# Value tiles that end one after the other, two weight blocks in space used once, and two bias loads and four query silus issued later

## The chip, the cores and the metric

One Trainium2 chip, all 8 cores. Every core runs the same program on its own 128 tokens of the sequence (with the tokens ahead of them, zero where there are none); the cores exchange nothing. The metric is the device time in microseconds (us) of the slowest core. PE is the engine of the matmuls, DVE the vector engine, ACT the scalar engine, POOL GpSimd, and SP only issues transfers.

## The reference

One layer, cut to what the change touches:

```python
h = rmsnorm(x, g_mix)
proj = h @ w_in                    # q|k|v of mixer A, q|k|v of mixer B, z, beta, decay, gates a|b
y_a = chunked_band_attention(q_a, k_a, v_a, rel_bias)    # 8 heads, 9 chunks of 64 keys, bias per head
c = silu(causal_depthwise_conv(conv_in, conv_w))         # q_b, k_b, v_b
o_b = gated_delta_rule(q_b, k_b, v_b, g, beta)           # WY form, scan over chunks
y_b = rmsnorm(o_b, w_onorm) * silu(z)
merged = sigmoid(gate_a) * (y_a @ w_a) + sigmoid(gate_b) * (y_b @ w_b)
x = x + merged @ w_out
x = x + (silu(gu[..., :D_FF]) * gu[..., D_FF:]) @ w_down  # gu = rmsnorm(x) @ w_gate_up
x = x + sigmoid(rmsnorm(x) @ w_ple_gate) * (p @ w_ple_proj)
return rmsnorm(x, g_final)
```

## The kernel before

**Weights.** All weights come as 136 blocks of 128x1024 float32 (512 KB). A block goes through three hands. SP loads it into a raw slot (`raw0`, `raw1`, ...; L742). ACT rounds it to the matmul type (`make_hi`, L637). DVE makes the remainder (`make_lo`, L641), which counts the semaphore `lo_made` up; with that the raw slot is free again. PE multiplies with both parts in three passes. "hi n" and "lo n" below are these two operations for block n. SP's queue is in order (`RAW_ORDER`): a load that waits holds back all loads behind it.

**Raw slots.** Blocks 0 to 23 pass through two slots. For block 24 on (24 to 27 are the gate z, 28 to 43 the four halves of the branch gates) nine more slots are put where older data lay; each is free when a named step of mixer B is over (the inverse spread, the recursion's rounds `tr_ready`, `R_made` 1 to 7, and for the last of them also `kq_ready`, the product of the last keys and the queries). From then on each slot is used again when the lo of its last block is made.

**Order of the work.** Numbered steps set it by hand: `PIECES[step]` lists what PE multiplies in a step, `STAGES[step]` what else every engine does there, and each engine's program runs through the steps. `ENDED[step]` are the jobs whose last piece falls into a step. Steps 21 to 36 are the five value tiles of mixer A (`value`, jobs 24 to 28, blocks 8 to 11), taken two and three at a time, one piece of the contraction each, so that all five end in steps 35 and 36; ACT empties them from PSUM into `va_tok` (L858). Steps 37 to 60 are mixer B's inverse and recursion, with the convolved queries (`conv_q`), the keys and the queries of mixer A between them. `n32`, `u32`, `n64`, `u64` are the four products of a round of the inverse, `vtok` turns a tile of B's values (PE L1706, ACT L973), and needs every value silu. Steps 61 to 66 are z and the first gates (PE L1542), step 67 on is the attention, one head after the other, with the last gates between them, then the branch products (PE L1752).

Values, keys and queries of B pass a silu on ACT (L851). A query's silu waits for DVE's four taps (`finish_query`, L1206 and L1209) and stood two steps behind the step in which its job ends. `cq` is the buffer of that query before its taps.

**Bias.** The attention's bias comes in four loads of two heads (640 KB each), issued from ACT's queue (L1000): `bias` 0 and 1 in the recursion, 2 and 3 together in step 63. DVE adds them to the scores (L1259).

Of the kernel before, what the change touches and what calls it, by code (L numbers as in the profile page):

```python
# [134 lines left out]
_order = [(j, i) for j in range(VALUE_JOBS[0]) for i in range(KT)]  # L137
_order += [(j, i) for i in range(KT) for j in VALUE_JOBS]
_order += [(j, i) for j in range(VALUE_JOBS[-1] + 1, len(JOBS)) for i in range(KT)]
# [28 lines left out]
MORE_AT = tuple(FIRST_LATE + n for n in (4,5,6,9,10,16))  # L168
RAW_SLOT = [n % EARLY_RAW if n < N_WIDE else (n - N_WIDE + EARLY_RAW) % RAW for n in range(MORE_AT[0])]
_in_turn = [(MORE_AT[0] - N_WIDE + EARLY_RAW + s) % RAW for s in range(RAW)]  # L170
for _n in range(MORE_AT[0], N_BLOCKS):
    RAW_SLOT.append(RAW + MORE_AT.index(_n) if _n in MORE_AT else _in_turn.pop(0))
    _in_turn.append(RAW_SLOT[_n])


def raw_slot(n):
    return RAW_SLOT[n]
# [67 lines left out]
def steps_of_pieces():  # L245

    steps = []
    for j in range(FIRST_JOBS, Z_JOB + 1):
        if JOBS[j].kind == "value":
            if j == VALUE_JOBS[0]:  # L250
                for i in range(KT):
                    steps += [[(v, i) for v in VALUE_JOBS[:2]], [(v, i) for v in VALUE_JOBS[2:]]]
        elif JOBS[j].kind in ("key", "z"):
            steps += [[(j, i) for i in range(HALF)], [(j, i) for i in range(HALF, KT)]]
        else:
            steps.append([(j, i) for i in range(KT)])
# [47 lines left out]
def stages():  # L304
# [60 lines left out]
    put(last + 1, "qs")  # L365
    for n, step in enumerate((c0 + 10, c0 + 16, last + 2, last + 2)):
        put(step, "bias", n)
# [10 lines left out]
for _step in range(ATTENTION0):  # L378
    SILU_ORDER += [n for name, n in STAGES[_step] if name == "silu"]
    SILU_ORDER += [JOBS[j].feature for j in (ENDED[_step - 2] if _step > 1 else ()) if JOBS[j].kind == "conv_q"]  # L380
SILUS_OF_V = max(SILU_ORDER.index(f) for f in range(B_HEADS)) + 1
# [23 lines left out]
def raw_order():  # L405


    def freed(n):
        if n < N_WIDE:
            return next(s for s in range(len(PIECES)) if weights_by(s - 1) >= n - EARLY_RAW)  # L410
        t = n - N_WIDE - 1
        return LEVELS0 + 8 if t < 0 else RECURSION0 + 3 * t + (0 if t else 2)

    first = N_WIDE + WIDE_RAW
    return sorted(range(EARLY_RAW, first), key=lambda n: (freed(n), n)) + list(range(first, N_BLOCKS))
# [5 lines left out]
def hybrid_block(nc, x_t, x_own, p_t, blocks, consts_d, params_d, gains_d, bias_d, out_d, gc_rows):  # L421
# [4 lines left out]
    with ctx:  # L426
# [25 lines left out]
        convin = [at(f"convin{n}", [P, PAD + S], f32, 96 * K + 4128 * n) for n in range(2)]  # L452
        cq = at("cq", [P, Q_COLS], f32, 121 * K)
        va_tok = at("va_tok", [P, 5, PAIRS * P], f32, 104 * K)
# [74 lines left out]
        raw += [at(f"raw{EARLY_RAW + s}", [P, 1024], f32, (60 + 4 * s if s else 203) * K) for s in range(WIDE_RAW)]  # L529
        raw += [at(f"raw{RAW + s}", [P, 1024], f32, o * K) for s, o in enumerate((128, 132, 136, 8, 12, 124))]  # L530
        w_early = [[at(f"w{s}_{n}", [P, 1024], f32r, (179 + 8 * s + 4 * n) * K) for n in range(2)] for s in range(EARLY_W)]
# [64 lines left out]
        x_loaded = [sem(f"x_loaded{k}") for k in range(KT)]  # L596
        raw_loaded = [sem(f"raw_loaded{s}") for s in range(RAW + len(MORE_AT))]
        mask_loaded = [sem(f"mask_loaded{s}") for s in range(2)]
# [113 lines left out]
        def _(sp):  # L712
# [6 lines left out]
            for n in RAW_ORDER:  # L719
                last = RAW_BEFORE[n][0]  # L720
                if n in MORE_AT:

                    s = MORE_AT.index(n)
                    if s == 5:
                        sp.wait_ge(yT_ready, 2)
                    else:
                        sp.wait_ge(sc_read, (4, 4, 5, A_HEADS, A_HEADS)[s])
                elif last is None:

                    t = n - N_WIDE - 1  # L730
                    if t < 0:
# [70 lines left out]
        def _(act):  # L802
# [70 lines left out]
            for step in range(ATTENTION0):  # L873
                for j in ended_before(step):
                    if j in VALUE_JOBS[:3]:
                        empty(j)
                for name, n in STAGES[step]:
# [103 lines left out]
                    if name == "kq":  # L981
                        act.wait_ge(kq_ready, 1)
                        log_exp()
                        square_sums(q_ps, oq, ssq)
                        A(ln_q[:, :], ssq[:, :], ACT.Ln, bias=eps_col)
# [15 lines left out]
                    if name == "osum":  # L1001
# [4 lines left out]
                        act.drain()  # L1006
                        A(ro[:, :], ln_o[:, :], ACT.Exp, scale=-0.5).then_inc(o_inv_made, 1)
                ahead.to(weights_by(step))
                for j in ended_before(step - 1) if step else ():
                    if JOBS[j].kind == "conv_q":  # L1010
                        silu(JOBS[j].feature)
                for j in ended_before(step):
                    if EMPTIED_BY_ACT[j] and j not in VALUE_JOBS[:3]:
                        empty(j)
# [143 lines left out]
        def _(dve):  # L1158
# [53 lines left out]
            def empty(j):  # L1212
# [9 lines left out]
                else:  # L1222

                    more = bank_of(j)[:, job.width:2 * job.width]
                    if job.kind == "conv_q":
                        f -= FEATS
                        dst = cq[:, :]
                    else:
                        dst = qa[:, f, :]
# [197 lines left out]

            ahead.to(FIRST_LATE - 1)
            dve.wait_ge(yT_hi, 2)
# [544 lines left out]
```

## Time and profile before

| what | value |
|---|---|
| median of 3 runs (lowest to highest) | 472.43 us (471.36 to 472.45) |
| the profiled execution | 471.43 us |
| span of its slowest core, core 6 | 469.6 us |
| spans of cores 0 to 7 | 468.7, 457.0, 455.7, 466.5, 465.4, 460.8, 469.6, 466.3 us |
| PE busy on core 6 | 434.4 us, 92% |
| DVE, ACT busy | 346.0 us (74%), 292.0 us (62%) |
| moved by DMA | 85.97 MB, mean 183 GB/s |

The profile is of one execution; its rows are those of core 6 unless another core is named. The execution's time is 1.8 us above the span of its slowest core. Busy time says little here, since PE is busy nearly everywhere: a busy PE can run at the lower of its two clocks (1.2 and 2.4 GHz; the granted clock is printed as a share, 1.00 is 2.4 GHz), and what counts is the stretch in which a core falls behind the others.

### The profile page before, as it was taken

To read this page: it belongs to the slowest core of one execution; us is meant where nothing else is said; L and a number is where in the kernel's file an instruction comes from. 1 tells how busy PE (TensorE), PEld (TensorE's weight loads), DVE (VectorE), ACT (ScalarE), POOL (GpSimd) and SP (SyncE) were. 2 spreads that over 40 slices of the span, in tenths; PEclk is the share of its full clock that TensorE was granted. 3 is DMA by queue.
4 is the path that set the end of the run, shared out by engine and by line. 5 is a ranking of instruction groups with operands and counts; after the bars stand their busy time and mean duration, and the time that the engine had idled before them with its cause. 6 is when DMAs were issued, how large, how long until landed. Compare 5 with 4: busy or idle time off the path is not lost.

```text
span 469.6 us, 7375 instructions; the slowest of 8 cores (455.7 to 469.6 us)
## 1 busy us (share of the span) xinstructions
PE 434.4 (92%) x2784; PEld 377.4 (80%) x2784; DVE 346.0 (74%) x508; ACT 292.0 (62%) x493; POOL 37.7 (8%) x46
## 2 busy tenths in 40 slices
PE   2999999999999879999999979998889899999982
PEld 2979999999988769999999746787667688888862
DVE  4966747865888961538659867856898899999785
ACT  5914776557142662735438865667678788687695
POOL 0001205310000691000000000000000000000000
PEclk9998999999999985999999987999999999999998
DMA  7825165541121231064622999669699999999901
GB/s 236 290 68 157 25 112 112 96 63 45 47 89 46 91 136 47 1 225 123 213 91 73 292 347 344 243 210 282 225 279 354 342 334 315 337 335 330 314 7 45
DMA packets 27428, 85.97 MB, mean 183 GB/s; under 512 B 2656, under 2 KB 7040, under 8 KB 27392
## 3 DMA queue, kind: packets, MB, share of 16 engines
q1 hardware_dynamic: 21312, 76.43, 49.4%
q0 software_dynamic: 4736, 4.19, 5.7%
q10 hardware_dynamic: 1344, 4.87, 3.7%
q8 instruction: 22, 0.36, 0.3%
q14 instruction: 14, 0.11, 0.1%
HBM read 84.94 MB, written 0.54 MB: 182 GB/s over the span
## 4 chain that ended last, share of the span: by engine, by line
PE 56%; DVE 21%; ACT 9%; DMA 5%; issue 4%; DVEq 4%; ACTq 1%; SPq 0%
PE acc L1752 12%; PE acc L1556 8%; PE pair_b L1752 6%; DVE kvb L1200 5%; PE one L1593 4%; DMA raw<-blocks 4%; DVE w L641 3%; PE pair_a L1556 3%; PE acc L1542 3%; PE pair_a L1609 2%; DVE Y L1334 2%; DVE solved L1331 2%; ACT gcb L933 2%; PE acc L1550 2%; ACT L809 2%
## 5 line engine op out<-in xcount | busy, mean ns | idle before, releaser
L637 ACT ACTIVATE w<-raw 128x1024 fp32r<-128x1024 f32 x62 | 63.4, 1054 | 25.8 <-DMA raw<-blocks 22.1
L641 DVE TENSOR_TENSOR w<-raw,w 128x1024 fp32r<-128x1024 f32 x62 | 74.0, 1221 | 6.2 <-ACT w L637 6.1
L641 DVE TENSOR_TENSOR wl<-raw,wl 128x1024 fp32r<-128x1024 f32 x54 | 63.4, 1218 | 4.4 <-ACT wl L637 4.3
L1556 PE MATMUL acc<-h_new,w 128*128 128x320 f32 x328 | 58.6, 332 | 0.0
L1556 PEld LDWEIGHTS acc<-h_new,w 128*128 128x128 f32 x328 | 53.6, 205 | 0.1
L637 ACT ACTIVATE wl<-raw 128x1024 fp32r<-128x1024 f32 x54 | 53.3, 1053 | 0.1
L1752 PE MATMUL acc<-wl,hT 128*128 128x512 f32 x192 | 46.8, 393 | 1.3 <-DVE wl L641 1.2
L1752 PEld LDWEIGHTS acc<-wl,hT 128*128 128x128 f32 x192 | 35.5, 188 | 10.1 <-issue 1.8
L1200 DVE SCALAR_TENSOR_TENSOR kvb<-convin,params,kvb 128x1024 f32<-128x1024 f32 x24 | 31.1, 1294 | 3.3 <-ACT kvb L885 1.5
L1556 PE MATMUL pair_a<-h_new,w 128*128 128x320 f32 x184 | 29.3, 309 | 0.0
L809 ACT ACT_TABLE_LOAD x17 | 21.8, 1283 | 9.9 <-DVE kvb L1200 8.3
L1542 PE MATMUL acc<-w,h_new 128*128 128x512 f32 x84 | 24.9, 425 | 3.1 <-ACT gate_sb L865 3.1
L1556 PEld LDWEIGHTS pair_a<-h_new,w 128*128 128x128 f32 x184 | 27.6, 188 | 0.0
L1752 PE MATMUL acc<-w,hT 128*128 128x512 f32 x96 | 23.7, 394 | 0.5 <-DVE w L641 0.5
L1542 PEld LDWEIGHTS acc<-w,h_new 128*128 128x128 f32 x84 | 16.4, 203 | 7.0 <-issue 3.7
L1752 PEld LDWEIGHTS acc<-w,hT 128*128 128x128 f32 x96 | 17.9, 188 | 4.9 <-DVE w L641 0.9
L1752 PE MATMUL pair_b<-wl,hidT 128*128 128x512 f32 x84 | 21.5, 402 | 0.0
L637 ACT ACTIVATE h_new<-raw 128x1024 fp32r<-128x1024 f32 x16 | 16.7, 1053 | 7.1 <-DMA raw<-blocks 4.8
L1542 PE MATMUL acc<-h_new 128*128 128x512 f32 x72 | 19.1, 406 | 0.8 <-ACT z_unit L863 0.8
L641 DVE TENSOR_TENSOR h_new<-raw,h_new 128x1024 fp32r<-128x1024 f32 x16 | 19.2, 1218 | 0.6 <-ACT h_new L637 0.4
L1556 PE MATMUL pair_a<-h_old,w 128*128 128x384 f32 x96 | 18.0, 342 | 0.0
L1556 PE MATMUL acc<-h_old,w 128*128 128x384 f32 x88 | 17.8, 344 | 0.0
(306 smaller groups left out, 859.5 us busy)
## 6 DMA issues: line engine op xcount, KB each, us to landing
raw<-blocks SPq DMA_DIRECT2D x136, 512.0 KB, 11.8
x_sb<-x_t SPq DMA_DIRECT2D x8, 512.0 KB, 10.2
bias<-bias ACTq DMA_DIRECT2D x4, 640.0 KB, 7.4
gcb<-consts POOLq DMA_DIRECT2D x4, 512.0 KB, 5.2
gcb<-gc_rows POOLq DMA_DIRECT2D x4, 512.0 KB, 11.9
gain<-gains ACTq DMA_DIRECT2D x3, 512.0 KB, 9.2
x_res<-x_own ACTq DMA_DIRECT2D x1, 512.0 KB, 6.8
out<-out_sb SPq DMA_DIRECT2D x2, 256.0 KB, 2.2
```

What stands on the lines that cost most here:

```text
L637: nc.scalar.activation(w_part(n, 0), raw_block(n), ACT.Copy).then_inc(hi_made, 1)
L641: nc.vector.tensor_tensor(w_part(n, 1), raw_block(n), w_part(n, 0).bitcast(f32), ALU.subtract).then_inc(lo_made, 1)
L809: nc.scalar.preload_act_table_set(name)
L933: last = A(gcb[n % 2][:, t, :], gcb[n % 2][:, t, :], ACT.Exp, bias=col(c_b, t, n))
L1200: last = STT(dst, moved(buf, s), tap(f, CONV - 1 - s), dst, ALU.mult, ALU.add)
L1331: TTs(step_of, Y[:, n + 1:, n:n + 1].to_broadcast([P, rest, n]), Y[:, n:n + 1, 0:n].to_broadcast([P, rest, n]), ALU.mult)
L1334: TTs(Y[:, n + 1:, 0:n], Y[:, n + 1:, 0:n], step_of, ALU.subtract)
L1542: last = mm(bank_of(j), h_new[:, a, k, own], w_columns(n, b, part), start=(first and a + b == 0), stop=(end and a == 1))
L1550: last = mm(both, w[0], h_new[:, :, k, window(job.tokens)], start=first, stop=end)
L1556: last = mm(bank_of(j)[:, :job.width], w_part(n, a)[:, part * P:(part + 1) * P], h, start=(first and a + b == 0), stop=(end and a == 1))
L1593: last = mm(out[:, h, :], left(h), right(h), start=True, stop=True)
L1752: last = mm(out, x[a][:, k, :], w_columns(n, b, part), start=(begins and i == 0 and a + b == 0), stop=(ends and i == len(pieces) - 1 and a ...
```

## The change

1. **Value tiles.** The first six pieces of the contraction are done as before for all five tiles; the last two are done tile by tile, so that tiles 0 to 4 end in steps 33, 34, 34, 35 and 36. ACT empties tiles 0 to 2 at the end of the step in which they end, tile 3 at the start of step 36 and tile 4 in step 37.
2. **Two blocks used once.** Two raw slots more (`raw17`, `raw18`) lie where the levels of the inverse had their matrices. Blocks 24 and 25 (z) load there when the last round's result is made (`tt_final`). Nothing else uses them. Blocks 26 to 34 take the nine slots, each two blocks later than before, and blocks 35 and 36 the two old ones. Since `oq` and `pT` lie in the same space, ACT waits in the stage `kq` for lo 25. `cq` makes room and gets a drain ahead of it.
3. **Bias.** Load 2 moves from step 63 to 64, load 3 to step 66.
4. **Query silus** stand three steps behind the end of their job instead of two, so that the first of them comes behind the last value silu.
5. **One lo later.** On DVE the lo of block 51 moves behind the remainder of `yT` (mixer A's output, turned), which the products of branch a wait for.

```diff
-_order += [(j, i) for i in range(KT) for j in VALUE_JOBS]
+VALUE_ORDER = [(j, i) for i in range(KT - 2) for j in VALUE_JOBS] + [(j, i) for j in VALUE_JOBS for i in (KT - 2, KT - 1)]
+_order += VALUE_ORDER
...
+ONCE_AT = (N_WIDE, N_WIDE + 1)
+ONCE = RAW + len(MORE_AT)
+RAW_SLOT = [n % EARLY_RAW for n in range(N_WIDE)] + [ONCE + s for s in range(len(ONCE_AT))]
+_in_turn = [(EARLY_RAW + s) % RAW for s in range(RAW)]
+for _n in range(N_WIDE + len(ONCE_AT), N_BLOCKS):
...
-                for i in range(KT):
-                    steps += [[(v, i) for v in VALUE_JOBS[:2]], [(v, i) for v in VALUE_JOBS[2:]]]
+                ends = list(itertools.accumulate([2, 3] * (KT - 2) + [3, 3, 2, 2]))
+                steps += [VALUE_ORDER[a:b] for a, b in zip([0] + ends, ends)]
...
-    for n, step in enumerate((c0 + 10, c0 + 16, last + 2, last + 2)):
+    for n, step in enumerate((c0 + 10, c0 + 16, last + 3, ATTENTION0 - 1)):
         put(step, "bias", n)
...
-        cq = at("cq", [P, Q_COLS], f32, 121 * K)
+        cq = at("cq", [P, Q_COLS], f32, 100.5 * K)
...
-        raw += [at(f"raw{RAW + s}", [P, 1024], f32, o * K) for s, o in enumerate((128, 132, 136, 8, 12, 124))]
+        raw += [at(f"raw{RAW + s}", [P, 1024], f32, o * K) for s, o in enumerate((128, 132, 136, 8, 12, 124, 114, 118))]
...
+                elif n in ONCE_AT:
+                    sp.wait_ge(tt_final, ROUNDS)
                 elif last is None:
 
-                    t = n - N_WIDE - 1
+                    t = raw_slot(n) - EARLY_RAW - 1
...
                 for j in ended_before(step):
-                    if j in VALUE_JOBS[:3]:
+                    if j == VALUE_JOBS[3]:
                         empty(j)
...
                     if name == "kq":
                         act.wait_ge(kq_ready, 1)
                         log_exp()
+                        lo_wait(act, ONCE_AT[-1])
                         square_sums(q_ps, oq, ssq)
...
+                for j in ENDED[step]:
+                    if j in VALUE_JOBS[:3]:
+                        empty(j)
                 ahead.to(weights_by(step))
-                for j in ended_before(step - 1) if step else ():
+                for j in ended_before(step - 2) if step > 1 else ():
                     if JOBS[j].kind == "conv_q":
                         silu(JOBS[j].feature)
...
-            ahead.to(FIRST_LATE - 1)
+            ahead.to(FIRST_LATE - 2)
             dve.wait_ge(yT_hi, 2)
```

How this moves instructions on the engines is shown at three places. The first is ACT around the end of the value tiles; before, it rounds block 14 (`wo`), spreads the inverse (L939), empties tiles 0 to 2, and copies the result of `n32` (L954, L955):

```order
L637 ACTIVATE wo_201<-raw_178 128x1024
L939 ACTIVATE aT_all<-TTc 32x8x32 x4
L858 ACTIVATE va_tok<-acc,rstd_tok 128x512
L858 ACTIVATE va_tok<-one,rstd_tok 128x512
L858 ACTIVATE va_tok<-acc,rstd_tok 128x512
L954 ACTIVATE Ns_87<-pair_a 32x256
L955 ACTIVATE Ns_87<-pair_a 32x256
```

The same place in the changed kernel:

```order
L866 ACTIVATE va_tok<-acc,rstd_tok 128x512
L643 ACTIVATE wo_203<-raw_178 128x1024
L866 ACTIVATE va_tok<-one,rstd_tok 128x512
L866 ACTIVATE va_tok<-acc,rstd_tok 128x512
L947 ACTIVATE aT_all<-TTc 32x8x32 x4
L866 ACTIVATE va_tok<-one,rstd_tok 128x512
L962 ACTIVATE Ns_87<-pair_a 32x256
L963 ACTIVATE Ns_87<-pair_a 32x256
```

Tile 0 is emptied ahead of block 14, and tile 3 has moved ahead of the copies, so that three tiles still stand between block 14 and the copies.

The second place is ACT some 10 us later, around the silus of the last value (`kvb`) and of the first query (`qb`). Before:

```order
L637 ACTIVATE w_0_199<-raw_178 128x1024
L851 ACTIVATE kvb<-kvb 128x8x128
L965 ACTIVATE Ns_88<-pair_b 64x512
L954 ACTIVATE Ns_87<-pair_a 32x256
L955 ACTIVATE Ns_87<-pair_a 32x256
L851 ACTIVATE qb<-qb 128x128
L851 ACTIVATE kvb<-kvb 128x8x128
L968 ACTIVATE aT_all<-pair_b 64x8x64
```

And in the changed kernel:

```order
L643 ACTIVATE w_0_201<-raw_178 128x1024
L859 ACTIVATE kvb<-kvb 128x8x128
L973 ACTIVATE Ns_88<-pair_b 64x512
L962 ACTIVATE Ns_87<-pair_a 32x256
L963 ACTIVATE Ns_87<-pair_a 32x256
L859 ACTIVATE kvb<-kvb 128x8x128
L976 ACTIVATE aT_all<-pair_b 64x8x64
L967 ACTIVATE aT_all<-pair_a 32x8x32
L968 ACTIVATE T_86<-pair_a 32x8x32
L969 ACTIVATE aT_all<-pair_a 32x8x32
L981 ACTIVATE kvb<-one,rinv 128x128 x4
L859 ACTIVATE qb<-qb 128x128
```

The query's silu now stands behind the last value silu and behind the evacuation of the first turned tile.

The third place is SP's queue of weight loads from the middle of the recursion on (what each load waits for stands behind it). Before, from block 24 (`raw2`) on:

```order
L742 DMA raw2_180<-blocks 128x1024 [waits spread_pool,spread_made]
L742 DMA raw5_183<-blocks 128x1024 [waits R_made]
L742 DMA raw1_179<-blocks 128x1024 [waits lo_made]
L742 DMA raw0_178<-blocks 128x1024 [waits lo_made]
L742 DMA raw6_184<-blocks 128x1024 [waits R_made]
L742 DMA raw1_179<-blocks 128x1024 [waits lo_made]
L742 DMA raw7_185<-blocks 128x1024 [waits R_made]
L742 DMA raw8_186<-blocks 128x1024 [waits R_made]
L742 DMA raw9_187<-blocks 128x1024 [waits R_made]
L742 DMA raw10_188<-blocks 128x1024 [waits kq_ready,R_made]
L742 DMA raw0_178<-blocks 128x1024 [waits lo_made]
L742 DMA raw1_179<-blocks 128x1024 [waits lo_made]
```

And in the changed kernel, from block 26 (`raw2`) on:

```order
L750 DMA raw2_180<-blocks 128x1024 [waits spread_pool,spread_made]
L750 DMA raw17_195<-blocks 128x1024 [waits tt_final]
L750 DMA raw18_196<-blocks 128x1024 [waits tt_final]
L750 DMA raw5_183<-blocks 128x1024 [waits R_made]
L750 DMA raw1_179<-blocks 128x1024 [waits lo_made]
L750 DMA raw0_178<-blocks 128x1024 [waits lo_made]
L750 DMA raw6_184<-blocks 128x1024 [waits R_made]
L750 DMA raw1_179<-blocks 128x1024 [waits lo_made]
L750 DMA raw7_185<-blocks 128x1024 [waits R_made]
L750 DMA raw8_186<-blocks 128x1024 [waits R_made]
L750 DMA raw9_187<-blocks 128x1024 [waits R_made]
L750 DMA raw10_188<-blocks 128x1024 [waits kq_ready,R_made]
```

The slots open at the same events, but each of the nine now takes the block two places further on: `raw10`, behind `kq_ready`, held block 32 and now holds block 34.

## Rows read from the trace of the kernel before

**Rows 1.** Windows of core 6 (window, its length, then the columns named)

```profile
core 6: us, PE busy (x) PEld busy (x) DVE busy (x) ACT busy (x) POOL busy (x), PEclk, DMA share, GB/s
158.00:192.00 34.00, 29.23 (x420) 27.05 (x416) 16.69 (x23) 19.34 (x41) 18.45 (x20) 0.80 0.24 79
262.00:292.00 30.00, 26.12 (x94) 17.54 (x93) 21.84 (x29) 18.57 (x33) 0.00 (x0) 0.83 1.00 331
285.00:340.00 55.00, 52.09 (x275) 40.28 (x275) 39.67 (x57) 35.61 (x52) 0.00 (x0) 0.97 0.78 256
```

**Rows 2.** Windows, core 2, the same columns

```profile
core 2 of [0, 1, 2, 3, 4, 5, 6, 7], span 455.7 us
262.00:292.00 30.00, 28.90 (x144) 20.10 (x142) 26.53 (x38) 22.26 (x35) 0.00 (x0) 1.00 1.00 342
```

**Rows 3.** Timeline, core 2 (start, us, instruction, [idle before]): gate, branch product

```profile
267.63 0.93 PE L1542 MATMUL acc<-w,h_new 128*128 128x512 f32 x3 [1.10 <-ACT gate_sb L865]
...
301.88 1.62 PE L1752 MATMUL acc<-w,yT 128*128 128x512 f32 x6 [0.36 <-issue]
```

**Rows 4.** Timeline of PE, core 6: the same two places, then branch a

```profile
276.86 0.94 PE L1542 MATMUL acc<-w,h_new 128*128 128x512 f32 x3 [3.12 <-ACT gate_sb L865]
...
315.89 1.63 PE L1752 MATMUL acc<-w,yT 128*128 128x512 f32 x6 [0.35 <-issue]
...
324.59 1.66 PE L1752 MATMUL one<-h_new,yT 128*128 128x512 f32 x6 [1.34 <-DVE yT L1430]
```

**Rows 5.** Waits, core 6, 258 to 282 us: total, times, longest

```profile
ACT h_new L637 <- DMA raw<-blocks: 4.8, 4, 3.0
...
PE acc L1542 <- ACT z_unit L863: 0.8, 1, 0.8
```

**Rows 6.** Weight loads issued from 253 to 264 us, core 6

```profile
L742 SPq DMA_DIRECT2D raw<-blocks x12: 327/430/1198, 253.4 to 263.5; - x12
...
DMA to landing us min/median/max: 5.6/14.2/18.1
```

**Rows 7.** Bias loads 2 and 3: timeline, core 6

```profile
260.90 0.98 ACTq L1000 DMA_DIRECT2D bias<-bias  x2
```

**Rows 8.** All uses of the bias, landing of its loads

```profile
L1259 DVE SCALAR_TENSOR_TENSOR sc<-pair_a,bias x8: 817/824/825, 272.7 to 307.3; 128x640 f32<-128x640 f32 x8
...
DMA to landing us min/median/max: 4.2/7.4/13.4
```

**Rows 9.** Timeline of PE, core 6: the first query, then the first turned tile

```profile
159.67 0.36 PE L1550 MATMUL acc<-h_new,w 128*128 128x264 f32 x1 [1.45 <-ACT va_tok L858]
...
173.13 1.11 PE L1706 MATMUL one<-consts,kvb 128*128 128x128 f32 x4 [1.91 <-ACT kvb L851]
```

**Rows 10.** Timeline of ACT, core 6, the same stretch

```profile
171.82 0.31 ACT L851 ACTIVATE qb<-qb 128x128 f32<-128x128 f32 x1 [1.64 <-DVE qb L1209]
172.04 1.04 ACT L851 ACTIVATE kvb<-kvb 128x1024 f32<-128x1024 f32 x1
```

**Rows 11.** Timeline of DVE, core 6: last value's taps, then some los

```profile
163.57 4.00 DVE L1200 SCALAR_TENSOR_TENSOR kvb<-convin,params,kvb 128x1024 f32<-128x1024 f32 x3
...
248.76 2.35 DVE L641 TENSOR_TENSOR h_new<-raw,h_new 128x1024 fp32r<-128x1024 f32 x2
...
253.34 0.16 DVE L1363 TENSOR_SCALAR rq<-rq 128x4 f32<-128x4 f32 x1
...
320.45 3.49 DVE L641 TENSOR_TENSOR w<-raw,w 128x1024 fp32r<-128x1024 f32 x3
```

**Rows 12.** Timeline of ACT, core 6: the stage kq, and hi 129

```profile
249.33 1.28 ACT L809 ACT_TABLE_LOAD   x1 [0.18 <-PE pair_b L1734]
...
441.41 1.05 ACT L637 ACTIVATE w<-raw 128x1024 fp32r<-128x1024 f32 x1
```

**Rows 13.** Landing of blocks 128 and 129 (issued 420.3 and 421.6), core 6

```profile
L742 SPq DMA_DIRECT2D raw<-blocks x2: 1250/1532/1814, 420.3 to 421.6; - x2
...
DMA to landing us min/median/max: 19.2/19.4/19.6
```

More of the change, by code:

```diff
@@ L8 @@
+import itertools
 import numpy as np
@@ L168 @@
 MORE_AT = tuple(FIRST_LATE + n for n in (4,5,6,9,10,16))
-RAW_SLOT = [n % EARLY_RAW if n < N_WIDE else (n - N_WIDE + EARLY_RAW) % RAW for n in range(MORE_AT[0])]
-_in_turn = [(MORE_AT[0] - N_WIDE + EARLY_RAW + s) % RAW for s in range(RAW)]
-for _n in range(MORE_AT[0], N_BLOCKS):
+ONCE_AT = (N_WIDE, N_WIDE + 1)
[3 more added lines that the diff above has]
+for _n in range(N_WIDE + len(ONCE_AT), N_BLOCKS):
     RAW_SLOT.append(RAW + MORE_AT.index(_n) if _n in MORE_AT else _in_turn.pop(0))
@@ L379 @@
     SILU_ORDER += [n for name, n in STAGES[_step] if name == "silu"]
-    SILU_ORDER += [JOBS[j].feature for j in (ENDED[_step - 2] if _step > 1 else ()) if JOBS[j].kind == "conv_q"]
+    SILU_ORDER += [JOBS[j].feature for j in (ENDED[_step - 3] if _step > 2 else ()) if JOBS[j].kind == "conv_q"]
 SILUS_OF_V = max(SILU_ORDER.index(f) for f in range(B_HEADS)) + 1
@@ L410, in freed @@
             return next(s for s in range(len(PIECES)) if weights_by(s - 1) >= n - EARLY_RAW)
-        t = n - N_WIDE - 1
+        if n in ONCE_AT:
+            return LEVELS0 + 9
+        t = raw_slot(n) - EARLY_RAW - 1
         return LEVELS0 + 8 if t < 0 else RECURSION0 + 3 * t + (0 if t else 2)
-    first = N_WIDE + WIDE_RAW
+    first = N_WIDE + WIDE_RAW + len(ONCE_AT)
     return sorted(range(EARLY_RAW, first), key=lambda n: (freed(n), n)) + list(range(first, N_BLOCKS))
@@ L596, in hybrid_block @@
         x_loaded = [sem(f"x_loaded{k}") for k in range(KT)]
-        raw_loaded = [sem(f"raw_loaded{s}") for s in range(RAW + len(MORE_AT))]
+        raw_loaded = [sem(f"raw_loaded{s}") for s in range(RAW + len(MORE_AT) + len(ONCE_AT))]
         mask_loaded = [sem(f"mask_loaded{s}") for s in range(2)]
@@ L727, in _ @@
                         sp.wait_ge(sc_read, (4, 4, 5, A_HEADS, A_HEADS)[s])
+                elif n in ONCE_AT:
+                    sp.wait_ge(tt_final, ROUNDS)
                 elif last is None:
-                    t = n - N_WIDE - 1
+                    t = raw_slot(n) - EARLY_RAW - 1
                     if t < 0:
@@ L1012, in _ @@
                 for j in ended_before(step):
-                    if EMPTIED_BY_ACT[j] and j not in VALUE_JOBS[:3]:
+                    if EMPTIED_BY_ACT[j] and j not in VALUE_JOBS[:4]:
                         empty(j)
@@ L1227, in empty @@
                         dst = cq[:, :]
+                        dve.drain()
                     else:
```

## The prediction

> **What bounds the kernel now.** I began with the spans of the cores (the table above). The metric is the slowest core, and though all run one program, core 6 needs 469.6 us and core 2 needs 455.7: 13.9 us are open that no work asks for. So I laid the two cores' timelines of PE side by side and looked for the stretch in which core 6 falls back. From the first branch product to the end they need the same: 469.6 - 315.89 = 153.7 us on core 6 [rows 4], 455.7 - 301.88 = 153.8 on core 2 [rows 3]. From the first piece of the last gate that PE waits for to the first branch product core 6 needs 315.89 - 276.86 = 39.03 us, core 2 301.88 - 267.63 = 34.25. The same instructions cost core 6 4.8 us more.
>
> The windows say why: in 262 to 292 us PE's granted clock is 0.83 on core 6 [rows 1] and 1.00 on core 2 [rows 2]. A share f of the time at 1.2 instead of 2.4 GHz lowers the mean by f/2, so a mean of 0.83 is f = 0.34, 10 us of 30 at the lower level, and at half speed 10 us do the work of 5. That is the 4.8 us. What PE did before the clock fell is in rows 4: it sat idle 3.12 us ahead of that piece, waiting for ACT to empty the gate before; on core 2 the same wait was 1.10 us [rows 3], and its clock stayed up. One more wait of 0.8 us for z stands shortly before [rows 5].
>
> The waits of ACT give the cause of the cause: its roundings wait 4.8 us in four pieces, 3.0 the longest, for weights that are still on their way [rows 5]. These weights come in a burst. When the last recursion steps set the slots free, SP issues 12 blocks between 253.4 and 263.5 us, landing after a median of 14.2 and at most 18.1 us [rows 6], and ACT adds two bias loads at 260.90 [rows 7]. In 262 to 292 us the DMA engines are busy the whole time (share 1.00, 331 GB/s), while in 158 to 192 they have a share of 0.24 [rows 1]. The transfers are crowded in one place and absent in another.
>
> **The change, part by part.**
>
> *Blocks 24 and 25 in space used once, bias later.* The order above shows what moves: two slots more open when the last round of the inverse is made, when the DMA engines have little to do, and each block from 26 on takes a slot that opens two places sooner, so the burst carries 2 x 0.52 = 1.05 MB less ahead of any given block. The 12 blocks and two biases are 6.29 + 1.31 = 7.6 MB, between 253.4 and at the latest 263.5 + 18.1 = 281.6 us: 7.6 MB / 28.2 us = 270 GB/s at least. At that rate two blocks are 3.9 us; with both biases out of the way of z and the first gates 2.36 MB, 8.7 us. ACT's waits are 4.8 us. The blocks alone nearly cover them, with the biases there are some 4 us to spare. I take the whole of PE's two waits: 3.12 + 0.76 (0.8 in the row) = **3.9 us**. Lower bound 0 (the loads are not sooner, case C), upper bound 3.9 + 1.5, if other small waits go too. That ACT rounds the two z blocks earlier is no new work, only a place in an ACT that is 62% busy.
>
> The Trainium skill, "DMA: Bandwidth & Descriptors", section "Issuing engines are not separate DMA queues", says that transfers started by different engines end on the same 16 engines and interleave. By it the bias loads on ACT's queue delay the weights on SP's, and moving them counts; were they apart, the sum would rest on the two blocks' 3.9 us alone, against 4.8 of waits. The share of 1.00 agrees as far as one row can.
>
> What could the later bias cost? Load 2 holds heads 4 and 5, load 3 heads 6 and 7. DVE's eight additions start between 272.7 and 307.3 us [rows 8], 4.9 us apart, so the fifth at about 292 and the seventh at about 302. Even issued as late as the gate's start (276.86) and with the longest landing of 13.4 us, load 2 is there at 290.3; load 3 has 10 us more. Cost 0; up to 2 us if a load in the fuller queue needs twice as long, and then before the fifth head.
>
> ACT's new wait in the stage kq: it now needs lo 25. The two los of 24 and 25 run from 248.76 for 2.35 us, to 251.11 [rows 11]; ACT's table load ahead of the squares ends at 249.33 + 1.28 = 250.61 [rows 12]. So ACT waits up to 0.5 us there, and with it the log of the query norms and the roundings behind. What needs that log is DVE's scaling of `rq`, which DVE reaches only at 253.34 [rows 11], 2.7 us after the squares could start; with the wait 2.2 us are left for four small squares and a log. I take 0, bounds 0 to 0.5.
>
> *The half clock at the gates.* If the 3.12 us wait goes, I expect what core 2 shows with 1.10 us of it: the clock stays at 1.00. That gives the difference of the two cores, **4.8 us**, bounds 0 (case B) and 4.8.
>
> The Trainium skill, "TensorE: Matmul & The Clock Gate", section "Why this matters for your kernels", says that TensorE falls back to its half clock after a pause between bursts of matmuls. Cores 2 and 6 agree with it; a core whose clock falls though its wait is short would not, and by that case B holds.
>
> *Query silus.* At 173.13 PE idles 1.91 us ahead of the first turned tile until the last value silu is done [rows 9]. ACT started that silu at 172.04, behind the query's silu at 171.82, which itself had waited 1.64 us for DVE's taps [rows 10]. The value's own taps were finished at 163.57 + 4.00 = 167.57 [rows 11]. So with the order turned the value silu can start 1.64 + 0.22 = **1.86 us** sooner, which is nearly all of PE's wait; lower bound 0, if the inverse's chain next to it, on the same engines, then sets the end. The query's silu is now behind the first turned tile; nobody needs it before the queries are normed, some steps later.
>
> *Value tiles.* PE idles 1.45 us ahead of the first query's piece, for ACT to empty a tile [rows 9]. Tile 0 is now emptied before block 14 and tile 3 after it, so block 14 is still followed by three tiles before ACT copies the inverse's `n32`. The query's piece gains up to 1.45, but the inverse needs those copies and its next product then waits as long: I take **0**, bounds 0 to 1.45.
>
> *Lo 51.* Ahead of branch a's products PE idles 1.34 us for the remainder of `yT` [rows 4], behind three los on DVE that take 3.49 us from 320.45 [rows 11]. One lo less is 3.49 / 3 = 1.16 us; I take **1.0**, a little less than the whole, in case ACT's half of `yT` ends soon behind. Bounds 0 and 1.16.
>
> The drain ahead of `cq` stands four times on a DVE that is 74% busy: 0.
>
> *Sum.* 3.9 + 4.8 + 1.86 + 0 + 1.0 = 11.6 us. The profiled execution took 471.43, so 459.9; it lies 1.0 us below the median, 472.43, so **461** for the median. A difference under 0.3% (1.4 us) is about what a measurement of this kernel can't tell from no change.
>
> **The rivals.**
>
> *B: the clock still falls at the gates on the slowest core.* For it: eight cores have to hold, one is enough to set the time, and the two clock rows come from one execution. Against it: the wait that precedes the fall goes on every core. Then the 4.8 us are not given back: 465.8.
>
> *C: the burst stays as long as it was.* For it: the DMA engines are full from 262 to 292 us; the slots behind `R_made` and `kq_ready` still open at the same moments, and SP fills them at once with the blocks two further on, so the bytes that are cut in front come in behind. Against it: z and the first gates are ahead of these in the queue. Then only 1.86 + 1.0 remain: 469.6.
>
> *D: the clock also stays up earlier.* In 158 to 192 us it is 0.80 [rows 1], so 0.4 x 34 = 13.6 us at the lower level. Removing the 1.9 and 1.45 us waits there could halve this: 13.6 / 2 x 0.5 = 3.4 us more, 457.6. Against it: PE works only 29.23 of 34 us there, in small products that wait for each other.
>
> *F: the end is set by the transfers.* Block 129's load is issued at 421.6 and lands 19.6 us later [rows 13], at 441.2; ACT rounds it at 441.41 [rows 12]: 0.2 us of margin on core 6. If the loads of the last stretch come no sooner than now, the whole gain is waited away: 472. Against it: in 285 to 340 us the DMA engines have a share of 0.78 [rows 1], which leaves 0.22 x 55 = 12 us for loads to move forward, just the size of the gain. Some part may be lost here, and that is the upper half of my range.
>
> *E, the other side: the half clock grows in the inverse.* Tile 3 is now emptied between the spread of the inverse and the copies of `n32`, and the 1.45 us that PE waited ahead of a full query piece become a wait between small products, where the clock is 0.80 already. If it then stays at the lower level, each further us costs 0.5. Against the 11.6 us it decides at 23 us more of half clock, and makes the kernel slower by 0.3% at 26. The rest of 158 to 192 us holds 0.6 x 34 = 20 us, so the fall must reach into the recursion behind it, say to 210: 38 us more, 19 us, 461 + 19 = 480. Against it: PE's wait is no longer than it was, and a 1.9 us wait close by goes.
>
> **How the numbers follow.** Sum as forecast 0.52, B 0.20, C 0.10, D 0.08, F 0.06, E 0.04. The time is that of the first, 461. From 456 (D, with 1.5 us of small waits) to 469 (B, with part of F) the range holds the first, B and D, 0.80, and a part of C. Faster by over 0.3%: the first, B, C but for its edge, and D, 0.88; within: F and C's edge, 0.08; slower: E, 0.04.
>
> **What would show it.** Right: the spans of all cores close to 455 to 459; ACT's waits for DMA in the z stretch under 2 us; no wait of PE for `gate_sb` over 1 us; the clock at 1.00 there on every core; PE's wait ahead of the first turned tile under 0.5 us; ACT's first value silu there some 1.9 us sooner against the taps. Wrong: a clock of 0.8 to 0.9 at the gates on the slowest core (B); DMA waits of ACT unchanged (C); waits of ACT for blocks around 129 of several us (F); a longer stretch of half clock ahead of 250 us (E); a wait of DVE for the fifth head's bias.

## The result and the profile after

| what | before | after |
|---|---|---|
| median (lowest to highest) | 472.44 us (471.36 to 472.85) | 459.82 us (457.77 to 460.70) |
| ratio, 95% interval | | 0.972 (0.968 to 0.977) |
| profiled execution | 471.43 us | 457.77 us |
| its slowest core, span | core 6, 469.6 us | core 3, 456.0 us |
| PE busy on the slowest core | 434.4 us, 92% | 424.4 us, 93% |
| moved by DMA | 85.97 MB | 85.97 MB |

Executions in which one die runs at a lower clock throughout are left out here and below, among them one of the changed kernel at 496.6 us. The kernel is 12.6 us (2.7%) faster; 461 was forecast.

The spans come first again, from the view of the cores:

```profile
core 0: 454.7 us, clock 0.987
core 1: 453.8 us, clock 0.988
core 2: 453.9 us, clock 0.992
core 3: 456.0 us, clock 0.993
core 4: 455.0 us, clock 0.992
core 5: 453.6 us, clock 0.997
core 6: 453.4 us, clock 0.988
core 7: 454.3 us, clock 0.992
```

The 13.9 us between the fastest and the slowest core have become 2.6. Core 2, the fastest before, gained only 455.7 - 453.9 = 1.8 us, core 6 gained 16.2: the change takes away what made cores differ.

Where core 6 gained is read from PE's timeline at four places. Before, the first piece of z stands here (the other places are in [rows 4, 9]):

```profile
251.78 0.47 PE L1542 MATMUL acc<-h_new 128*128 128x512 f32 x1
```

After, first turned tile, first piece of z, first branch product, and the products behind `yT`:

```profile
171.47 0.66 PE L1719 MATMUL one<-consts,kvb 128*128 128x128 f32 x4
...
244.54 0.70 PE L1555 MATMUL acc<-h_new 128*128 128x512 f32 x2
...
300.59 1.62 PE L1765 MATMUL acc<-w,yT 128*128 128x512 f32 x6 [0.35 <-issue]
...
308.17 1.66 PE L1765 MATMUL one<-h_new,yT 128*128 128x512 f32 x6 [0.23 <-DVE yT L1443]
```

| stretch on core 6 | before | after | gain |
|---|---|---|---|
| start to first turned tile | 173.13 | 171.47 | 1.7 |
| to the first piece of z | 78.65 | 73.07 | 5.6 |
| to the first branch product | 64.11 | 56.05 | 8.1 |
| to the end | 153.75 | 152.79 | 1.0 |

The third line is the gates. In the windows of core 6 (columns as in [rows 1], the stretches moved with the work):

```profile
158.00:192.00 34.00, 32.38 (x539) 30.19 (x532) 21.74 (x35) 23.89 (x52) 18.80 (x20) 0.95 0.26 82
255.00:285.00 30.00, 29.06 (x140) 20.92 (x139) 27.48 (x38) 23.56 (x44) 0.00 (x0) 1.00 1.00 326
```

At the gates the granted clock is 1.00 instead of 0.83 [rows 1], at the same DMA share of 1.00 and nearly the same rate: 326 GB/s, 331 before. The transfers are as crowded as they were; what has changed is which blocks are in the crowd. In 158 to 192 us the clock is 0.95 instead of 0.80: 13.6 us at the lower level have become 3.4. For the second line of the table, the windows of core 6 behind the first turned tile, before and after:

```profile
173.00:186.00 13.00, 12.87 (x91) 12.03 (x92) 1.44 (x3) 4.16 (x12) 4.71 (x8) 0.51 0.26 81
```

```profile
171.00:186.00 15.00, 14.90 (x267) 13.95 (x256) 4.84 (x9) 9.84 (x25) 6.83 (x10) 1.00 0.30 101
```

Before, PE spent nearly all of these 13 us at the lower level, which costs at most half of them; after, none. That is enough for the 5.6 us of the second line.

The loads of that burst, and the landing:

```profile
L750 SPq DMA_DIRECT2D raw<-blocks x10: 328/328/441, 246.2 to 256.3; - x10
...
DMA to landing us min/median/max: 3.3/7.5/13.0
```

Ten blocks instead of twelve in the same 10.1 us, and a median of 7.5 us to landing where it was 14.2 [rows 6]. The waits of core 6 from 240 to 272 us:

```profile
ACT oq L828 <- DVE h_new L647: 0.6, 1, 0.6
PE pair_a L1622 <- DVE sc L1272: 0.4, 1, 0.4
```

No wait of ACT for a weight is left in this stretch (4.8 us, [rows 5]), nor one of PE for `z_unit` or `gate_sb`; on other cores ACT still waits for a weight, 1.6 us at the longest, and no such wait reaches PE. The wait of ACT in `oq`, 0.6 us for lo 25, is the new wait in the stage kq.

### The profile page after: what moved, and what is told of

Read it like the earlier page. It is cut to its first block, busy times and chain, and to the rows that moved or that the text cites. A ratio compares the mean times of both kernels' runs of the same rounds, so it can differ in the third digit from the quotient of the medians.

```text
span 456.0 us, 7379 instructions; the slowest of 8 cores (453.4 to 456.0 us)
## 1 busy us (share of the span) xinstructions
PE 424.4 (93%) x2784; PEld 370.8 (81%) x2784; DVE 345.3 (76%) x508; ACT 291.6 (64%) x493; POOL 38.1 (8%) x46
## 2 busy tenths in 40 slices
DMA packets 27428, 85.97 MB, mean 189 GB/s; under 512 B 2656, under 2 KB 7040, under 8 KB 27392
## 4 chain that ended last, share of the span: by engine, by line
PE 42%; DVE 29%; ACT 13%; issue 6%; DMA 5%; DVEq 5%; ACTq 1%; SPq 0%
PE acc L1765 13%; PE pair_b L1765 6%; DVE w L647 5%; DVE kvb L1212 5%; PE acc L1569 4%; PE one L1606 4%; ACT L817 2%; DMA gcb<-gc_rows 2%; DVE Y L1347 2%; DVE solved L1344 2%; ACT gcb L941 2%; PE acc L1563 2%; PE one L1805 2%; DVE h_new L647 2%; PE acc L1555 2%
## 5 line engine op out<-in xcount | busy, mean ns | idle before, releaser
L1569 PE MATMUL acc<-h_new,w 128*128 128x320 f32 x328 | 55.3, 319 | 0.0
L1569 PEld LDWEIGHTS acc<-h_new,w 128*128 128x128 f32 x328 | 50.4, 193 | 0.1
L1555 PE MATMUL acc<-w,h_new 128*128 128x512 f32 x84 | 22.4, 398 | 0.0
L981 ACT ACTIVATE kvb<-one,rinv 128x128 f32<-128x128 f32 x32 | 9.1, 368 | 17.7 <-PE one L1719 17.7
L1555 PEld LDWEIGHTS acc<-w,h_new 128*128 128x128 f32 x84 | 15.4, 188 | 3.1
L1765 PEld LDWEIGHTS pair_b<-wl,hidT 128*128 128x128 f32 x84 | 15.3, 188 | 3.1
## 6 DMA issues: line engine op xcount, KB each, us to landing
x_sb<-x_t SPq DMA_DIRECT2D x8, 512.0 KB, 10.1
```

What stands on the lines that cost most here:

```text
L1555: last = mm(bank_of(j), h_new[:, a, k, own], w_columns(n, b, part), start=(first and a + b == 0), stop=(end and a == 1))
L1569: last = mm(bank_of(j)[:, :job.width], w_part(n, a)[:, part * P:(part + 1) * P], h, start=(first and a + b == 0), stop=(end and a == 1))
L1765: last = mm(out, x[a][:, k, :], w_columns(n, b, part), start=(begins and i == 0 and a + b == 0), stop=(ends and i == len(pieces) - 1 and a ...
```

## Experiments

All are told against the changed kernel or the one before. The metric is the slowest of eight cores and so moves with one unlucky core; beside it stands the mean span, over all eight cores of all executions of a kernel on that chip, which is steadier: 465.3 us before, 455.9 for the changed kernel.

### Each part undone, first attempt

Four kernels, each the changed one with one part taken back.

```diff
# u_once
-ONCE_AT = (N_WIDE, N_WIDE + 1)
+ONCE_AT = ()
...
# u_bias
-(c0 + 10, c0 + 16, last + 3, ATTENTION0 - 1)
+(c0 + 10, c0 + 16, last + 2, last + 2)
# u_silu
-for j in ended_before(step - 2) if step > 1 else ():
+for j in ended_before(step - 1) if step else ():
...
# u_value
-VALUE_ORDER = [... range(KT - 2) ...] + [...]
+VALUE_ORDER = [(j, i) for i in range(KT) for j in VALUE_JOBS]
...
```

> The changed kernel without the two once-used blocks (part 2 undone, the later bias loads kept). Theory of the prediction: either of the two measures takes enough bytes out of the burst ahead of the gates (1.05 MB or 1.31 MB), so PE waits at the gates up to 1.5 us and the clock stays at 1.00 there: 460 to 463 us. Rival, the two blocks alone matter: PE waits 3 us for gate_sb again, the clock falls on most cores, about 468 us.

> The changed kernel with bias loads 2 and 3 issued together in step 63 again (part 3 undone, the two once-used blocks kept). Theory of the prediction: the blocks alone cover 3.9 of the 4.8 us that ACT waited, so PE waits 1 to 2 us at the gates and the clock stays up: 460 to 463 us. Rival, the bias loads are what delays z and the gates: about 468 us with a clock near 0.85 there.

> The changed kernel with the query silus two steps behind their job's end again (part 4 undone). Theory of the prediction: PE waits 1.9 us ahead of the first turned tile, 461.7 us, and no more. Rival, case D: this wait is also what lets the clock fall behind it (172 to 186 us); then the lower level comes back there on some cores for 7 to 14 us and the slowest core needs 465 to 468 us.

> The changed kernel with all five value tiles ending in the last two steps again (part 1 undone). Theory of the prediction: nothing, 459 to 461 us, the 1.45 us wait stands ahead of the first query's piece again and the one ahead of u32 goes. Rival: the place of this wait decides whether the clock falls at 158 to 166 us on every core; then 1.7 to 3.5 us more, 462 to 464 us.

Beside these four the kernel before took 483.09 us, not 472.44, so their medians (473.81, 473.94, 475.91, 472.92 us) can't be compared with the times above and decide nothing. What can be read is the trace of u_once on cores 6 and 7, whose granted clock at the gates (255 to 290 us) was 1.00. Waits of core 6, then core 7, 248 to 285 us:

```profile
ACT h_new L643 <- DMA raw<-blocks: 1.0, 2, 0.7
...
ACT w L643 <- DMA raw<-blocks: 0.6, 1, 0.6
```

```profile
ACT h_new L643 <- DMA raw<-blocks: 4.9, 4, 2.7
...
PE acc L1554 <- DVE h_new L647: 1.7, 1, 1.7
...
PE acc L1554 <- ACT z_unit L871: 0.7, 1, 0.7
```

With the later bias loads alone core 6 hardly waits and needs 56.0 us from z to the first branch product, as in the changed kernel. On core 7 ACT waits 4.9 us, PE 2.5 us in two pieces (0.7 for z, 1.7 for a lo), and the stretch takes 57.95 us, without a fall of the clock. So on these two cores moving the bias loads alone does most of the work, and not all of it. This agrees with the rule of the Trainium skill cited in the prediction, "DMA: Bandwidth & Descriptors", section "Issuing engines are not separate DMA queues": with the bias loads out of the burst, ACT on core 6 waits 1.6 us for the weights on SP's queue. The other three kernels were run again, on a chip where the kernel before took 473 to 474 us.

### Both measures at the gates undone

```diff
# u_once_bias
-ONCE_AT = (N_WIDE, N_WIDE + 1)
+ONCE_AT = ()
...
-(c0 + 10, c0 + 16, last + 3, ATTENTION0 - 1)
+(c0 + 10, c0 + 16, last + 2, last + 2)
...
```

> The changed kernel as it is, beside the next three on one chip. 0.972 of the kernel before if the chip is undisturbed; z to the first branch product 56.0 us on every core.

> The changed kernel with parts 2 and 3 undone together (burst as before), the rest kept. Theory of the prediction, after each alone left the gates without a fall of the clock: the two measures stand in for each other, so with both gone PE waits 3 to 4 us at the gates, the granted clock is about 0.85 there on most cores, z to the first branch product is 61 to 64 us, and the kernel is 6 to 9 us slower than the changed one (466 to 469 us). Rival, the gain came from the value order or the silus which change when ACT and DVE come to the burst: 460 to 462 us, no fall.

The changed kernel here took 462.08 us, 0.977 of the one before (0.973 to 0.981), with 56.0 us from z to the first branch product on all eight cores. With both undone it took 469.14 us, 0.992 (0.989 to 0.995), the mean span 462.1. Its waits on core 0, 255 to 290 us, and the window of the same stretch:

```profile
ACT h_new L643 <- DMA raw<-blocks: 5.3, 6, 2.9
PE acc L1554 <- ACT gate_sb L873: 3.7, 1, 3.7
```

```profile
255.00:290.00 35.00, 30.19 (x112) 20.84 (x111) 25.03 (x33) 21.08 (x36) 0.00 (x0) 0.80 1.00 322
```

The wait for `gate_sb` is back, and on all eight cores the clock falls in this stretch (0.80 to 0.95). From z to the first branch product the cores need 61.3 to 65.8 us. The order of the value tiles and silus, which this kernel keeps, does nothing for the gates: the rival falls. The kernel is 7.1 us slower when both measures are missing, 6.1 by the mean span.

### The bias loads alone undone, again

> The changed kernel with bias loads 2 and 3 issued together in step 63 again, once more since the chip of the first run was disturbed at the gates. Theory of the prediction: the two blocks alone nearly cover ACT's 4.8 us of waits, PE waits at the gates no more than 1 us longer than in the changed kernel, no fall of the clock there, 0.972 to 0.980 of the kernel before. Rival: PE waits 2 us or more for gate_sb and the clock falls on some cores, 0.985 to 0.99.

461.96 us, 0.981 (0.975 to 0.987), mean span 457.0. On four cores the gates are as in the changed kernel (56.0 us from z to the first branch product). On cores 1 and 5 PE waits 1.1 us for `gate_sb` (56.35 and 56.30 us), on core 2 1.5 us and on core 7 2.0 us (58.2 and 58.7). Core 7, 255 to 290 us:

```profile
ACT h_new L643 <- DMA raw<-blocks: 2.6, 2, 2.4
PE acc L1555 <- ACT gate_sb L873: 2.0, 1, 2.0
```

```profile
255.00:290.00 35.00, 33.04 (x147) 23.58 (x146) 30.27 (x41) 26.68 (x48) 0.00 (x0) 0.95 1.01 322
```

The expectation holds for six cores, the rival for core 7 and, with a shorter wait than it named, for core 2; the ratio lies between the two. The blocks alone nearly cover the wait, as the bytes said (3.9 against 4.8 us), and where they don't, waits of 1.5 and 2.0 us are followed by 3.4 us at the lower level (0.95 of 35 us on both cores). Either measure does most of the work, the blocks on eight cores here and the bias loads on the two cores of u_once that can be read; with both, PE waits for ACT at the gates on no core of either trace of the changed kernel.

### A pause with the transfers left alone

The gain at the gates could come from the pause of PE or from what the full DMA engines do beside it. This kernel has the changed one's loads and holds ACT by rounding one block five times, with the same result each time.

```diff
# e_pause
+            for _ in range(4 if n == 39 else 0):
+                nc.scalar.activation(w_part(n, 0), raw_block(n), ACT.Copy)
+                act.drain()
             nc.scalar.activation(w_part(n, 0), raw_block(n), ACT.Copy).then_inc(hi_made, 1)
```

> The changed kernel with block 39 rounded five times instead of once (the same values), which holds ACT some 4 us ahead of the evacuation of the first gate; loads, bytes and the computation stay as they are. Theory of the prediction, a pause of PE is what lets the clock fall: PE waits about 3 us for gate_sb, then the clock falls for 7 to 14 us, together 6 to 9 us slower than the changed kernel. Rival, the full DMA engines or the work itself are what the clock answers to: only the pause of 3 us is lost and the clock stays at 1.00 at the gates.

468.01 us, 0.992 (0.988 to 0.995); mean span 463.4. PE on core 6 at the first gate, and the window of core 6:

```profile
269.87 1.49 PE L1558 MATMUL acc<-w,h_new 128*128 128x512 f32 x3 [3.91 <-ACT gate_sb L876]
```

```profile
255.00:290.00 35.00, 31.09 (x129) 21.21 (x128) 26.83 (x37) 26.86 (x45) 0.00 (x0) 0.90 0.89 274
```

On all eight cores PE waits 3.9 us, and on all eight the clock falls at the end of this wait (from 1.3 us before its end to 0.3 us after): 0.90 in the window on six, 0.80 on two, that is 7 or 14 us at the lower level. PE's idle time from 258 to 282 us rose by 3 us (0.93 to 3.9), the mean span by 7.4: 3 us are the pause, and 4.3 are the clock behind it, half of the 8.5 us that the average core spends at the lower level there.

The bytes are those of the changed kernel. ACT, held up, issues the last bias load later (268.20 instead of 260.64 us on core 6), and the DMA share is 0.89 to 0.95 on four cores and 0.98 to 1.00 on the others, no fuller than in the changed kernel. So the pause is enough to let the clock fall; that full DMA engines aren't is shown by the changed kernel, with a share of 1.00 and a clock of 1.00. Nor is it ACT's added work: in u_once_bias the clock falls with ACT busy for 21.1 of 35 us, and in the changed kernel it stays up with 26.2 on core 6. The Trainium skill, "TensorE: Matmul & The Clock Gate", section "Why this matters for your kernels", has this rule of the pause; the run agrees, with 3.9 us of wait and a clock of 0.80 to 0.90 behind it. The waits of 1.5 and 2.0 us in u_bias_b show that a shorter pause can be followed by a fall as well.

### The query silus undone, again

> The changed kernel with part 4 undone, as in the run before on a disturbed chip. Theory of the prediction: 1.9 us slower than the changed kernel. Rival, case D, which the run before spoke for (the lower level for 6.8 us at 172 us on six of eight cores): 1.9 us and 2 to 3.5 us of half clock behind it, 4 to 5.5 us slower.

462.70 us, 0.981 (0.977 to 0.985), against 0.977 of the changed kernel on the same chip: by the slowest core hardly a difference (0.6 us, inside the intervals). By the mean span it is plain: 458.6 against 455.9, 2.7 us. PE's waits on core 5, 157 to 180 us, and the window:

```profile
PE pair_a L1686 <- ACT Ns L963: 1.8, 1, 1.8
PE one L1719 <- ACT kvb L859: 1.4, 1, 1.4
PE pair_b L1708 <- ACT Ns L973: 1.4, 1, 1.4
```

```profile
158.00:192.00 34.00, 29.31 (x475) 27.27 (x472) 18.29 (x28) 21.82 (x46) 19.11 (x20) 0.90 0.25 80
```

The wait for the last value silu (L859) stands ahead of the turned tile again on seven of eight cores (1.4 to 2.3 us), and the mean clock of the eight cores in 158 to 192 us is 0.90, where the changed kernel on this chip has 0.95. On the average core PE idles 1.3 us more from 150 to 180 us, and spends 3.4 us more at the lower level, half of which is lost: together 3.0 us, near the 2.7. So the silus are worth a wait and about as much clock behind it: the rival was right in the mechanism, while its 4 to 5.5 us did not come. In the metric most of it is hidden: the slowest core of the changed kernel's profiled execution on this chip (core 7, 460.6 us, clock 0.80 in this stretch) has its fall at the wait ahead of `u32`, which is common to both.

### Value order and lo 51 undone

```diff
# u_lo
-            ahead.to(FIRST_LATE - 2)
+            ahead.to(FIRST_LATE - 1)
             dve.wait_ge(yT_hi, 2)
```

> The changed kernel with part 1 undone, once more. Theory of the prediction: 0, that is 0.972 to 0.978 of the kernel before; PE's wait of 1.5 us stands ahead of the first query's piece instead of u32. Rival, the wait's place lets the clock fall for longer at 158 to 166 us: 6.8 us or more of the lower level on most cores there, the first turned tile 1.5 to 2.5 us later on each, 0.978 to 0.983.

> The changed kernel with part 5 undone: the lo of block 51 stands ahead of yT's remainder again. Theory of the prediction: the first branch product to the end takes 153.7 us on every core, as before the change, instead of 152.7; 1.0 us on the whole, 0.976 to 0.980. Rival, the 1.0 us of that stretch comes from loads that land earlier: 152.7 us stays.

u_value_b: 461.25 us, 0.978 (0.973 to 0.983), mean span 456.0: no difference. PE on core 6 waits where it did before the change, and as long:

```profile
160.86 0.36 PE L1560 MATMUL acc<-h_new,w 128*128 128x264 f32 x1 [1.45 <-ACT va_tok L866]
```

The clock of 158 to 192 us averages 0.92 over the cores, 0.95 in the changed kernel. The lower level lasts 6.8 us or more on four of the eight cores, as the rival said of most, but the 1.5 to 2.5 us that it named don't follow: neither the mean span nor the first turned tile (173.7 us on the average core, 172.1 and 173.9 in the two traces of the changed kernel) shows a loss.

u_lo: 460.65 us, 0.974 (0.972 to 0.976), mean span 456.6, 0.7 above the changed kernel. By the metric nothing; the trace shows it. First branch product to the end takes 153.7 to 153.8 us on all eight cores, 152.5 to 153.3 in the two traces of the changed kernel, so the rival falls. The wait on core 6 is back to the hundredth of [rows 4]:

```profile
310.97 0.73 PE L1765 MATMUL one<-h_new,yT 128*128 128x512 f32 x2 [1.34 <-DVE yT L1443]
```

### A further step: tile 3 behind the copies

In the changed kernel PE waits 1.5 us ahead of `u32`. ACT on core 6:

```profile
156.30 1.06 ACT L643 ACTIVATE wo<-raw 128x1024 fp32r<-128x1024 f32 x1 [3.49 <-DMA raw<-blocks]
157.26 0.67 ACT L866 ACTIVATE va_tok<-one,rstd_tok 128x512 f32<-128x512 f32 x1
157.83 0.68 ACT L866 ACTIVATE va_tok<-acc,rstd_tok 128x512 f32<-128x512 f32 x1
158.40 1.68 ACT L947 ACTIVATE aT_all<-TTc 32x256 f32<-32x256 f32 x4
160.11 0.69 ACT L866 ACTIVATE va_tok<-one,rstd_tok 128x512 f32<-128x512 f32 x1
160.82 0.38 ACT L962 ACTIVATE Ns<-pair_a 32x256 f32<-32x256 f32 x1
161.21 0.38 ACT L963 ACTIVATE Ns<-pair_a 32x256 f32<-32x256 f32 x1
```

ACT is late from 156.30 on, for block 14, and works without a gap from there to the copies. This edit was meant to put tile 3 behind them:

```diff
# t3_late
-                for j in ended_before(step):
-                    if j == VALUE_JOBS[3]:
-                        empty(j)
...
-                    if EMPTIED_BY_ACT[j] and j not in VALUE_JOBS[:4]:
+                    if EMPTIED_BY_ACT[j] and j not in VALUE_JOBS[:3]:
```

> The changed kernel with value tile 3 emptied at the end of step 36, behind the copies of n32 and the rounding of block 15, instead of ahead of them. PE's wait ahead of u32 in the changed kernel is ACT's chain from block 14 over three tiles and the spread to these copies; one tile of 0.69 us less: the wait falls from 1.5 to 0.8 us, and with it, if the pause matters for the clock, the lower level at 160 to 166 us becomes rarer: 0.5 to 1.5 us faster, 0.969 to 0.976. Rival: PE waits as long for the tile's bank or for DVE's part of the copies, no change.

460.27 us, 0.972 (0.970 to 0.974), mean span 455.7: not to be told from the changed kernel. The reason is that the edit moved nothing. ACT on core 0:

```profile
161.64 0.69 ACT L866 ACTIVATE va_tok<-one,rstd_tok 128x512 f32<-128x512 f32 x1
162.35 0.37 ACT L959 ACTIVATE Ns<-pair_a 32x256 f32<-32x256 f32 x1
162.74 0.38 ACT L960 ACTIVATE Ns<-pair_a 32x256 f32<-32x256 f32 x1
```

Tile 3 still stands ahead of the copies, three tiles still follow block 14, and ACT runs the same instructions in the same order as in the changed kernel: the copies belong to a step behind step 36, and the end of step 36 lies ahead of them. So neither the expectation nor its rival was tried, and what tile 3 behind the copies would give stays open.

What the run does show is the scatter of one order of work. The wait ahead of `u32` is 1.1 to 1.8 us on its cores, 0.3 to 2.0 in the two traces of the changed kernel. The mean span is 455.7 us, against 455.1 and 455.9 in the two sets of executions of the changed kernel, so a difference under 1 us says little. Seven traces here (the changed kernel twice, u_once_bias, u_bias_b, e_pause, u_lo and this one) have the same order on PE, ACT and DVE up to 185 us, and yet a core spends between 0 and 13.7 us of the stretch from 158 to 192 us at the lower level.

## Why the prediction was right, point by point

**The bound.** Right: cores fall back at the gates when PE pauses and its clock falls. e_pause shows the link from pause to clock with the same bytes and DMA engines no fuller, and the changed kernel shows that the clock stays up with the DMA engines as full as before.

**Gates, 3.9 + 4.8 us.** The mechanism was right and the sum a little large: core 6 gained 8.1 of 8.7. The first term was mis-sized: PE's idle time on core 6 around the gates went from 3.88 to 0.95 us, 2.9 us instead of 3.9, since some 0.9 us of short waits for DVE's scores (two waits, 0.5 the longest) now stand there. The rest, 5.1, is the clock. Case B didn't occur on any core of either trace of the changed kernel. Case C didn't either: ACT's 4.8 us of waits for weights went, and u_once_bias brings them back. Undoing both cost 7.1 us by the metric.

**Two blocks or the bias.** The prediction held the blocks alone to be just enough and the biases to leave room. u_bias_b and u_once show each alone leaving 1.1 to 2.5 us of waits for ACT or a lo on single cores, and none with both. For the slowest of eight cores the spare room counts.

**Query silus, 1.86 us.** The wait went: ahead of the first turned tile 0.1 us is left. On core 6 it is in the first line of the table (1.7 us). The second line, 5.6 us, is clock, for which the sum had nothing; it was set apart as case D with 3.4 us at 0.08, and is the largest error of the sum. How much of these 5.6 us the silus gave isn't shown: with them undone core 6 spent 3.4 us of 158 to 192 at the lower level, not 13.6. On the average core they are worth 2.7 us, and what case D said of the clock came true: 8.5 us at the lower level before, 2.6 and 3.4 in the two traces of the changed kernel.

This error didn't spoil the forecast, because the slowest core after the change is another: core 6 gained 16.2 us where 11.6 were forecast, but is now the fastest; the slowest is 2.6 us above it, so that the span of the slowest core fell by 13.6 us and the median by 12.6. The sum was made for one core; the metric changes cores. That it came within 1.2 us of the median is in part luck of these two errors.

**Value tiles, 0.** Right, u_value_b: on core 6 the 1.45 us move from the query's piece to `u32` and back.

**Lo 51, 1.0 us.** Right to the tenth: 0.23 us of wait are left of 1.34, and the stretch from the first branch product on is 1.0 us shorter on core 6, 0.9 to 1.3 on each core.

**Edits at nothing.** ACT waits 0.6 us for lo 25, the bound was 0.5, and no wait of PE follows from it. No wait of DVE for a bias is in the trace of core 6. Case F: on core 6 no wait of ACT for a weight in flight is left from 300 us to the end. Case E: the clock between 158 and 192 us rose.

**The parts together.** By the mean span the parts undone add up: both measures at the gates 6.1 us, the silus 2.7, lo 51 0.7 and the value tiles 0.1, 9.6 in all, where the whole change is worth 465.3 - 455.9 = 9.4 us. Within the scatter of 1 us no part of the average core's gain is left without a cause.

## What to carry to other kernels

When the slowest of several equal cores sets the time, lay its timeline beside the fastest one's first: their difference says what can be won without removing work, and the stretch in which it arises says where to look for the cause. Price a pause of PE by the clock behind it too; here 3 us more of waiting cost 6 to 9 at the gates. Before the time of an edit is read, its trace must show that the instructions moved. Where a wait is just covered, cover it twice, since the core with the least room sets the time, and judge small edits by stretches of the trace on all cores, not by the maximum over them.

## What was not expected of the hardware

The fall of the clock isn't decided by the last wait alone. In one execution of the changed kernel (the repeated one) PE waited 1.5 and 1.7 us ahead of `u32` on cores 1 and 4, whose clock in 158 to 192 us was 1.00, and 1.8 us on core 7, where it was 0.80. At the gates 2.0 us of wait were followed by 0.95 of 35 us, 3.9 us by 0.90 on six cores and 0.80 on two. In the kernel before, core 5 waited 1.9 us for `gate_sb` and had 0.85 in 255 to 290 us, while cores 3, 4 and 7 waited 3.4 to 3.7 us and had 0.90. Why equal waits cost one core twice what they cost another stayed open; it wasn't tried.
